# Encoder trunk on one core: the prompt's columns of x loaded first, the sample's behind the second weights

## The chip, the cores and the metric

One core of one Trainium2 chip runs the kernel. The metric is the device time of one execution in microseconds (us). The profile that is read here belongs to one such execution, and its times count from the start of that execution's span.

## The reference

A bidirectional encoder of two layers is applied to two groups of tokens with shared weights: a prompt of 512 tokens and a sample of 256, each 1024 wide, with one conditioning vector c for each group. Cut to what matters for the opening:

```
def rms_norm(x, g):
    xf = x.astype(jnp.float32)
    y = xf * lax.rsqrt(jnp.mean(xf * xf, axis=-1, keepdims=True) + EPS) * g.astype(jnp.float32)
    return y.astype(x.dtype)
...
    mod = jax.nn.silu(c) @ w_ada + b_ada
    shift, scale, gate = jnp.split(mod, 3, axis=-1)
    h = rms_norm(x, ln_g) * (1.0 + scale[:, None, :]) + shift[:, None, :]

    def cols(lo, width):
        return h @ w_in[:, lo:lo + width]

    qa = cols(COL_A_Q, A_QK_WIDTH).reshape(B, S, A_HEADS, 2, A_QK_DIM).transpose(0, 2, 3, 1, 4)
```

After this, three attention branches work on columns of `h @ w_in`, are gated, projected and merged, and a gated output projection is added to x. Nothing behind the opening is touched by the change.

## The kernel before

All 768 tokens lie along the free axis and the 1024 features in eight chunks of 128 partitions: `merged[:, k, :]` holds chunk k of x, prompt columns 0 to 511 and sample columns 512 to 767. "Half 0" is the prompt, "half 1" the sample. Matrix products are made from a high and a low part of each operand (`act_hi`, `act_lo`, `w_hi`, `w_lo`), three matmuls for one.

The order of the work is written out by hand, engine by engine; each engine takes its instructions strictly in that order and waits on semaphores. In the opening of layer 0:

- SyncE's queue issues the eight loads of x (L897), small constants, and then in a fixed order the strips `first_ada` 0 to 7 of the modulation weights (`load_first`, L894, 1 MB each), the weight pieces `PIECES[0]` to `PIECES[3]` (L1014) and further constants.
- ScalarE squares the sixteen half chunks of x (`squares`, L1449), VectorE adds them up (`add_squares`, L2017), and TensorE sums over the partitions with a matrix of ones (`mean_squares`, L1196), prompt first, then sample. `roots` on ScalarE (L1480, L1483) makes the reciprocal root.
- TensorE multiplies the strip k with silu(c) (`first_columns(k)`, L1117, into ps_pv), ScalarE copies the result (`copy_first`, L1474), TensorE turns it (`first_turn(k)`, L1130, into ps_tr), and VectorE makes shift and gain of chunk k from it (`first_gain(k)`, L2000 and L2006).
- For each half chunk VectorE makes `normed_chunk` (L2024), ScalarE adds the shift and rounds (`normed_high`, L1490, into act_hi), and VectorE makes the rest (`normed_low`, L2033, into act_lo). The order of the half chunks is `normed_in_order(0)`: prompt and sample alternate, k by k. On VectorE `normed_low` runs one place behind `normed_chunk` in this order.
- TensorE's loop `joint_tiles(0)` (matmuls at L1142) goes over k = 0 to 6 for the first four tiles of 128 prompt tokens at once. A pass k waits for the low part of prompt chunk k, multiplies tiles 0 and 1, does `first_columns(k + 2)`, tile 2, `first_turn(k + 2)` and tile 3. Then k = 7 is done for the four tiles, and after that the two sample tiles follow (L1063), which wait for the sample's low parts chunk by chunk.
- Between these, VectorE makes the low parts of the weight pieces (`low_part`, L2472), the row constants (`prepare_rows`, L1960 to L1969) and `prepare_lambda`; ScalarE makes the high parts (`high_part`, L1441).

The wait that opens a pass, and the order of a pass on VectorE, in few lines:

```
                    elif k == 4 or k == (1 if l == 0 else 0):
                        pe.wait_ge(*w_lo_ready.at(pieces_of(units[0])[k // 4]))
                    pe.wait_ge(*lo_ready.at((l, 0, k)))
...
                    if l == 0 and half == 0:
                        first_gain(k)
                    if l == 0 or n >= AHEAD:
                        normed_chunk(l, half, k)
                    if n > (AHEAD if l > 0 else 1):
                        normed_low(l, *order[n - 1])
```

Of the kernel before, what the change touches and what calls it, by code (L numbers as in the profile page):

```python
# [19 lines left out]
SEQ, DEC = 512, 256  # L20
TOK = SEQ + DEC
KC = D // P
# [195 lines left out]
def normed_in_order(l):  # L218

    if l == 0:  # L220
        return [(half, k) for k in range(KC) for half in range(2)]
    return [(half, k) for half in range(2) for k in range(KC)]


def opened(u):
# [194 lines left out]
def build(nc, x_in, c_in, w, w_gate, w_branch, w_mod, w_strip, w_first, rows, cols, ada_first, rpb, ident_in, sum_in, rope_a, rope_c, mask_c, mask_s, mask_b, lam_c, y):  # L420
    ctx = ExitStack()
    with ctx:
# [152 lines left out]
        def sem(name):  # L575
            return ctx.enter_context(nc.semaphore(name))

        def tally(name, events, unit=1):
            return Tally(sem(name), events, unit)
# [23 lines left out]
        silu_step = sem("silu_step")  # L603
        c_ready = sem("c_ready")
        x_loaded = [sem(f"x_loaded{k}") for k in range(KC)]
        c_loaded = sem("c_loaded")
        first_small_in = sem("first_small_in")
        lam_c_in = sem("lam_c_in")
# [22 lines left out]
        dot_done = tally("dot_done", DOTS)  # L631
        mod_summed = tally("mod_summed", adas)
        sq_all = tally("sq_all", halves)
        sq_added = tally("sq_added", [(l, n) for l in layers for n in range(2, 16)])
        ms_ready = tally("ms_ready", [(l, half) for l in layers for half in range(2)])
        ln_all = tally("ln_all", [(l, half) for l in layers for half in range(2)])
        rn_ready = tally("rn_ready", [(l, half) for l in layers for half in range(2)])
# [115 lines left out]

        def squared(l, n):

            return (n // 2, n % 2) if l == 0 else OUTPUTS[n]

        def last_square(l, half):
            return max(n for n in range(2 * KC) if squared(l, n)[1] == half)
# [97 lines left out]
        def _(sp):  # L857
# [36 lines left out]
                sp.dma_start(first_ada[k][:], w_first[k]).then_inc(first_in[k], 16)  # L894

            for k in range(KC):
                sp.dma_start(merged[:, k, :], x_in[:, k, :]).then_inc(x_loaded[k], 16)  # L897
            for dst, src in ((ada_b, ada_first), (sums, sum_in)):
                sp.dma_start(dst[:], src).then_inc(first_small_in, 16)
            sp.dma_start(col[:], cols[0]).then_inc(*col_in.inc(0))  # L900
# [70 lines left out]
            for p in PIECES:  # L971
                b = SLOT_OF[p]
                if p[0] == "z" and p[2:] == ("C", 2):
                    load_quarters(groups_of(p[1])[0])
                if p[0] == "o" and p[2] == 0:
                    load_groups(p[1])
                if p == PIECES[1]:
                    load_first(1)
                    sp.dma_start(row_lam[:], rows[0, 768:1024].partition_broadcast(P)).then_inc(*lam_in.inc(0))
                    sp.dma_start(row[:], rows[0, 0:768].partition_broadcast(P)).then_inc(*row_in.inc(0))  # L980
                    load_first(2)
                if p == PIECES[2]:
                    for k in range(3, KC - 2):
                        load_first(k)
                    for dst, src in ((ident, ident_in), (cos_a, rope_a)):
                        sp.dma_start(dst[:], src).then_inc(consts_in, 16)
                    for k in range(KC - 2, KC):
                        load_first(k)
                if p[0] == "q" and p[1] > 0 and p in FIRST_PIECES[p[1]][:2]:

                    sp.wait_ge(*proj_ready.at(("b", *groups_of(p[1] - 1)[-1], 3)))
                if p in PIECES[2:4]:

                    sp.wait_ge(*first_done.at(b - 2))
                if p == PIECES[4]:
                    for dst, src in ((mb_bits, mask_b), (cos_c, rope_c), (mc_bits, mask_c), (ms_bits, mask_s)):
                        sp.dma_start(dst[:], src).then_inc(later_in, 16)
                if p[0] == "q" and p[5] == 0:

                    if p[2] == "B" and p[3] > 1:  # L1000
                        load_biases(p[1], p[3] - 1)
                    if p[2:5] == ("C", 0, 0):
                        load_biases(p[1], HEADS - 1)
                before = BEFORE_IN_SLOT[p]
                if before and before[0] == "q" and before[2] == "C" and before[4:] == (0, 0):
                    for t in range(4):
                        move_values(before[1], before[3], t)
                if before:

                    sp.wait_ge(*proj_ready.at(UNITS[LAST_USE[BEFORE_IN_SLOT[p]]]))  # L1010
                if p[0] == "a":
                    sp.dma_start(w_ada[b][:], w_mod[adas.index(p)]).then_inc(*w_in[b].inc(p))
                else:
                    sp.dma_start(w_raw[b][:, 0:WIDTH[p[0]]], w[STORED[p], :, 0:WIDTH[p[0]]]).then_inc(*w_in[b].inc(p))  # L1014
                if p[0] == "q" and p[2:] == ("A", 3, 0, 1):
                    load_biases(p[1], 0)
# [41 lines left out]
        def _(pe):  # L1058
# [75 lines left out]
            def joint_tiles(l):  # L1134
# [24 lines left out]
                for k in range(KC - APART[l]):  # L1159
                    ready(k)  # L1160
                    if l == 0:
                        for u in units[:2]:
                            one(u, k)
                        if k + 2 < KC:
                            first_columns(k + 2)
                        one(units[2], k)
                        if k + 2 < KC:
                            first_turn(k + 2)
                        one(units[3], k)
                    else:  # L1170

                        for u in units[2:] + units[:2]:
                            if k == 0:
                                claim(u)
                            one(u, k)
                    if l > 0 and k == 2:
                        mean_squares(l, 1)
                if l == 0:

# [137 lines left out]
            pe.wait_ge(c_ready, 1)  # L1317
            mean_squares(0, 0)
            first_columns(0)
            mean_squares(0, 1)  # L1320

            for n, u in enumerate(UNITS):
                l = u[1]
# [103 lines left out]
        def _(act):  # L1427
# [15 lines left out]
            def squares(l, n):  # L1443
                f, half = squared(l, n)
                c0, m = COLS[half]
                if n >= 5:
                    act.wait_ge(*sq_added.at((l, n - 3)))
                dst = sq_sum[half][:] if n < 2 else sq_new[n % 3][:, 0:m]
                act.activation(dst, merged[:, f, c0:c0 + m], ACT.Square).then_inc(*sq_all.inc((l, n)))  # L1449

            def load_strip(s):
# [51 lines left out]
            def norm(l):  # L1503
                if l == 0:
                    roots(l, 0)
                    copy_first(0)
                    high_part(PIECES[0])
                for half, k in normed_in_order(l):
                    if l > 0 and half == 0 and k < AHEAD:
                        continue  # L1510
                    if (half, k) == (0, AHEAD + 2) if l > 0 else (half, k) == (1, 0):
                        roots(l, 1)
                    if l > 0 and (half, k) in ((0, AHEAD + 1), (0, KC - 1)):
                        high_part(FIRST_PIECES[l][2 if k < KC - 1 else 3])
                    normed_high(l, half, k)
                    if l == 0 and half == 0 and k + 1 < KC:
                        copy_first(k + 1)
                    if (l, half, k) == (0, 1, 1):
                        high_part(PIECES[1])
                    if (l, half, k) == (0, 1, 4):  # L1520
                        lambda_exp(0)
                    if l == 0 and half == 1 and k in (5, 6):
                        high_part(PIECES[k - 3])

            def move_high(l, n):

# [303 lines left out]
            act.dma_start(lamc[:], lam_c).then_inc(lam_c_in, 16)  # L1830
            act.wait_ge(c_loaded, 16)
            act.activation(c_silu[:], c_t[:], ACT.Exp, scale=-1.0).then_inc(silu_step, 1)
            for n in range(2 * KC):
                act.wait_ge(x_loaded[n // 2], 16)
                squares(0, n)

            for n, u in enumerate(UNITS):
# [97 lines left out]
        def _(dve):  # L1935
# [74 lines left out]
            def add_squares(l, n):  # L2010
                half = squared(l, n)[1]
                c0, m = COLS[half]
                dve.wait_ge(*sq_all.at((l, n)))
                same = [i for i in range(2, n) if squared(l, i)[1] == half]
                if same:
                    dve.wait_ge(*sq_added.at((l, same[-1])))
                dve.tensor_tensor(sq_sum[half][:], sq_sum[half][:], sq_new[n % 3][:, 0:m], ALU.add  # L2017
                                  ).then_inc(*sq_added.inc((l, n)))
# [32 lines left out]
            def norm(l):  # L2051
# [1 line left out]
                    begin_low_part()  # L2053
                order = normed_in_order(l)
                for n, (half, k) in enumerate(order):
                    if (l, half, k) == (0, 0, KC - 1):
                        low_columns(FIRST_PIECES[l][2], 0, WIDTH["q"] // 2)
                    if l == 0 and half == 0:
                        first_gain(k)
# [6 lines left out]
                        low_part(PIECES[0])  # L2066
                    if l > 0 and (half, k) == (0, AHEAD + 1):
                        finish_squares(l - 1)
                    if (l, half, k) == (0, 1, 1):
                        prepare_rows(0)  # L2070
                    if (l, half, k) == (0, 1, 2):
                        low_part(PIECES[1])
                    if (l, half, k) == (0, 1, 4):
                        prepare_lambda(0)
                    if l > 0 and (half, k) == (0, AHEAD + 1):
                        low_part(FIRST_PIECES[l][2])
# [398 lines left out]
            def low_part(p):  # L2475
                low_columns(p, 384 if p == PIECES[0] else 0, WIDTH[p[0]]).then_inc(*w_lo_ready.inc(p))

            for n in range(2, 16):
                add_squares(0, n)
            for n, u in enumerate(UNITS):  # L2480
                l = u[1]
# [253 lines left out]
```

## Time and profile before

| | before |
|---|---|
| median of 3 runs | 2323.67 us (2323.22 to 2325.91) |
| profiled execution | 2324.93 us, span 2323.1 us |
| TensorE busy | 2279.5 us, 98% of the span |
| VectorE busy | 1680.4 us, 72% |
| ScalarE busy | 1118.4 us, 48% |
| GpSimd busy | 57.0 us, 2% |
| DMA, mean over the span | 86 GB/s |

In the rows below PE is TensorE (PEld its weight loads), DVE VectorE, ACT ScalarE, SPq the queue of SyncE. A row of the chain of waits has a start, a duration and what it is. A row of the timeline has start, duration, engine, line of the kernel, operation, output and inputs, shape and count; in brackets stands the idle time ahead of it and who ended it. "x3" means three instructions merged into one row. The chain's rows are cut where one step releases the next, so they can be shorter than the instructions themselves.

### The profile page before, as it was taken

To read this page: it belongs to the slowest core of one execution; us is meant where nothing else is said; L and a number is where in the kernel's file an instruction comes from. 1 tells how busy PE (TensorE), PEld (TensorE's weight loads), DVE (VectorE), ACT (ScalarE), POOL (GpSimd) and SP (SyncE) were. 2 spreads that over 40 slices of the span, in tenths; PEclk is the share of its full clock that TensorE was granted. 3 is DMA by queue.
4 is the path that set the end of the run, shared out by engine and by line. 5 is a ranking of instruction groups with operands and counts; after the bars stand their busy time and mean duration, and the time that the engine had idled before them with its cause. 6 is when DMAs were issued, how large, how long until landed. Compare 5 with 4: busy or idle time off the path is not lost.

```text
span 2323.1 us, 41879 instructions
## 1 busy us (share of the span) xinstructions
PE 2279.5 (98%) x15260; PEld 2134.2 (92%) x15260; DVE 1680.4 (72%) x4632; ACT 1118.4 (48%) x3067; POOL 57.0 (2%) x103
## 2 busy tenths in 40 slices
PE   7999999999999999999999999999999999999999
PEld 5888989999998999999888899899999989999998
DVE  7898888777765666676578867777877656576772
ACT  5667565444444443334356765754444354343440
POOL 0000110000000000000001002100000000000000
PEclk9999999999999999999999999999999999999999
DMA  7311321111113233221521121121111223333223
GB/s 284 117 55 53 126 80 60 59 57 60 56 58 110 76 123 119 92 98 62 171 80 35 43 75 44 58 83 60 56 57 36 83 88 112 106 113 97 87 91 118
DMA packets 77179, 199.76 MB, mean 86 GB/s; under 512 B 12080, under 2 KB 33200, under 8 KB 74544
## 3 DMA queue, kind: packets, MB, share of 16 engines
q1 hardware_dynamic: 58512, 162.43, 20.5%
q10 hardware_dynamic: 18464, 34.66, 4.2%
q8 instruction: 123, 2.02, 0.4%
q14 instruction: 80, 0.66, 0.1%
HBM read 176.07 MB, written 18.88 MB: 84 GB/s over the span
## 4 chain that ended last, share of the span: by engine, by line
PE 83%; DVE 9%; ACT 4%; issue 3%; DMA 2%; SPq 0%; ACTq 0%; DVEq 0%
PE ps_proj L1063 51%; PE ps_score L1107 10%; PE ps_pt L1107 8%; PE ps_pt L1256 2%; PE ps_score L1240 2%; PE ps_score L1224 1%; PE ps_pv L1292 1%; PE ps_pv L1273 1%; DVE top L2162 1%; DMA y_part<-parked 1%; PE ps_tr L1307 1%; PE ps_tr L1308 1%; PE ps_pv L1286 1%; ACT probs L1684 1%; ACT act_hi L1531 1%
## 5 line engine op out<-in xcount | busy, mean ns | idle before, releaser
L1063 PE MATMUL ps_proj<-w_hi,act_hi 128*128 128x384 f32 x1824 | 633.2, 347 | 3.5 <-ACT act_hi L1531 2.3
L1063 PE MATMUL ps_proj<-w_hi,act_lo 128*128 128x384 f32 x1824 | 612.6, 336 | 0.0
L1063 PE MATMUL ps_proj<-w_lo,act_hi 128*128 128x384 f32 x1824 | 612.3, 336 | 0.0
L1063 PEld LDWEIGHTS ps_proj<-w_hi,act_hi 128*128 128x128 f32 x1824 | 343.1, 188 | 8.7 <-ACT act_hi L1531 6.0
L1063 PEld LDWEIGHTS ps_proj<-w_lo,act_hi 128*128 128x128 f32 x1824 | 343.6, 188 | 0.0
L1063 PEld LDWEIGHTS ps_proj<-w_hi,act_lo 128*128 128x128 f32 x1824 | 342.8, 188 | 0.0
L2091 DVE TENSOR_REDUCE ssq<-square 128x2 f32<-128x256 f32 (+1 forms) x228 | 95.4, 418 | 185.0 <-ACT square L1629 183.9
L1629 ACT ACTIVATE square<-ps_proj 128x256 f32<-128x256 f32 x228 | 88.1, 386 | 257.5 <-PE ps_proj L1063 257.4
L2472 DVE TENSOR_TENSOR w_lo<-w_raw,w_hi 128x1536 fp32r<-128x1536 f32 (+3 forms) x105 | 169.1, 1611 | 21.0 <-ACT w_hi L1441 20.3
L1441 ACT ACTIVATE w_hi<-w_raw 128x1536 fp32r<-128x1536 f32 (+2 forms) x104 | 144.2, 1386 | 43.8 <-DMA w_raw<-in_w 20.4
L2380 DVE TENSOR_TENSOR s_lo<-s_raw,s_hi 128x512 fp32r<-128x512 f32 x224 | 150.5, 684 | 1.8
L1787 ACT ACTIVATE s_hi<-s_raw 128x512 fp32r<-128x512 f32 x224 | 130.6, 619 | 14.0 <-DVE s_raw L2370 13.9
L1651 ACT ACTIVATE rstd_ln<-ssq,eps 128x2 f32<-128x2 f32 (+1 forms) x240 | 71.4, 298 | 126.5 <-DVE ssq L2091 126.5
L1107 PE MATMUL ps_score<-act_hi,s_hi 128*128 128x384 f32 x384 | 128.9, 336 | 0.0
L1107 PE MATMUL ps_score<-act_hi,s_lo 128*128 128x384 f32 x384 | 128.4, 334 | 0.0
L1063 PE MATMUL ps_proj<-yz_hi,wb_hi 128*128 128x384 f32 x384 | 128.4, 334 | 0.0
L1107 PE MATMUL ps_score<-act_lo,s_hi 128*128 128x384 f32 x384 | 128.4, 334 | 0.0
L1063 PE MATMUL ps_proj<-yz_hi,wb_lo 128*128 128x384 f32 x384 | 128.3, 334 | 0.0
L1063 PE MATMUL ps_proj<-yz_lo,wb_hi 128*128 128x384 f32 x384 | 128.3, 334 | 0.0
L1737 ACT ACTIVATE kept<-ps_score 128x384 f32<-128x384 f32 x64 | 31.4, 490 | 181.7 <-PE ps_score L1107 163.4
L2142 DVE TENSOR_TENSOR qk<-turned,newton 128x256 f32<-128x256 f32 x192 | 82.2, 428 | 26.0 <-PE ps_tr L1308 2.1
L2097 DVE TENSOR_TENSOR gained<-ps_proj,row 128x256 f32<-128x256 f32 x232 | 96.3, 415 | 0.7 <-ACT qkv L1634 0.5
(264 smaller groups left out, 5078.6 us busy)
## 6 DMA issues: line engine op xcount, KB each, us to landing
w_raw<-in_w SPq DMA_DIRECT2D x80, 768.0 KB, 5.6
s_raw<-in_w_gate SPq DMA_DIRECT2D x96, 256.0 KB, 3.2
w_raw<-in_w SPq DMA_DIRECT2D x24, 512.0 KB, 3.6
wb_raw<-in_w_branch SPq DMA_DIRECT2D x24, 512.0 KB, 3.7
w_ada<-in_w_mod SPq DMA_DIRECT2D x6, 1536.0 KB, 7.6
first_ada<-in_w_first SPq DMA_DIRECT2D x8, 1024.0 KB, 13.0
w<-in_w_gate SPq DMA_DIRECT2D x32, 256.0 KB, 3.8
strip<-in_w_strip ACTq DMA_DIRECT2D x15, 512.0 KB, 3.7
```

The source lines that it names most:

```text
L1063: op = pe.matmul(out, sta[s](k), mov[m](k), start=(k == 0 and n == 0), stop=(k == chunks - 1 and n == 2))
L1107: op = pe.matmul(sum_bank(u), (s_hi, s_lo)[s][i][:, k, :], moved_in(x, m)[:, k, :], start=opens and k == 0 and n == 0, stop=k == HK - 1 an ...
L1240: op = pe.matmul(ps_score[:, c0:c0 + keys], q, k, start=True, stop=True)
L1441: act.activation(w_hi[b][:, c0:n], w_raw[b][:, c0:n], ACT.Copy).then_inc(*w_hi_ready.inc(p))
L1629: act.activation(square[:], made(u, 0, 256), ACT.Square).then_inc(*sq_ready.inc(u))
L1651: act.activation(rstd_ln[:, 0:segs], squares_of(u), ACT.Ln, bias=eps[:], scale=1.0 / d).then_inc(*ln_ready.inc(u))
L1787: act.activation(s_hi[i][:], s_raw[i][:], ACT.Copy).then_inc(*s_hi_ready.inc((g, c)))
L2091: dve.tensor_reduce(squares_of(u), square[:].rearrange("p (s d) -> p s d", s=segs), AX.X, ALU.add).then_inc(*ssq_ready.inc(u))
L2097: dve.tensor_tensor(gained[:], made(u, 0, 256), gains, ALU.mult).then_inc(*dve_read.inc(u))
L2142: dve.tensor_tensor(qk[:].rearrange("p (s d) -> p s d", s=segs), src[:].rearrange("p (s d) -> p s d", s=segs), r, ALU.mult).then_inc(*qk_r ...
L2380: dve.tensor_tensor(s_lo[i][:], s_raw[i][:], s_hi[i][:].bitcast(F32), ALU.subtract).then_inc(*s_lo_ready.inc((g, c)))
L2472: return dve.tensor_tensor(w_lo[b][:, c0:c1], w_raw[b][:, c0:c1], w_hi[b][:, c0:c1].bitcast(F32), ALU.subtract)
```

## The change

The eight loads of x at the head of SyncE's queue take only the prompt's columns. The sample's columns come in one DMA, which is issued behind `PIECES[1]` and ahead of `first_ada` 3. ScalarE squares the prompt's eight chunks at the start, and the sample's eight in two groups of four, behind `copy_first(3)` and behind `copy_first(4)`, after a wait for the new semaphore; VectorE's adds move with them. TensorE's sum of the sample's squares moves from ahead of `joint_tiles` to the end of its pass k = 3. The order of the normed half chunks becomes six of the prompt, and then the rest mixed. Weight parts, row constants and lambda are attached to other places of that order.

```diff
 def normed_in_order(l):
 
     if l == 0:
-        return [(half, k) for k in range(KC) for half in range(2)]
+        late = [(1, 0), (1, 1), (0, 6), (1, 2), (1, 3), (0, 7), (1, 4), (1, 5), (1, 6), (1, 7)]
+        return [(0, k) for k in range(6)] + late
     return [(half, k) for half in range(2) for k in range(KC)]
+
+def first_squares(l):
+
+    return (0, KC) if l == 0 else (0, 1)
...
-            return (n // 2, n % 2) if l == 0 else OUTPUTS[n]
+            return (n % KC, n // KC) if l == 0 else OUTPUTS[n]
...
-                sp.dma_start(merged[:, k, :], x_in[:, k, :]).then_inc(x_loaded[k], 16)
+                sp.dma_start(merged[:, k, 0:SEQ], x_in[:, k, 0:SEQ]).then_inc(x_loaded[k], 16)
...
                 if p == PIECES[2]:
+                    sp.dma_start(merged[:, :, SEQ:TOK], x_in[:, :, SEQ:TOK]).then_inc(x_sample_in, 16)
                     for k in range(3, KC - 2):
                         load_first(k)
...
-                    if l > 0 and k == 2:
+                    if k == (3 if l == 0 else 2):
                         mean_squares(l, 1)
...
             mean_squares(0, 0)
             first_columns(0)
-            mean_squares(0, 1)
...
-                if n >= 5:
+                if n >= 3 and n - 3 not in first_squares(l):
                     act.wait_ge(*sq_added.at((l, n - 3)))
-                dst = sq_sum[half][:] if n < 2 else sq_new[n % 3][:, 0:m]
+                dst = sq_sum[half][:] if n in first_squares(l) else sq_new[n % 3][:, 0:m]
...
                     if l == 0 and half == 0 and k + 1 < KC:
                         copy_first(k + 1)
-                    if (l, half, k) == (0, 1, 1):
+                    if (l, half, k) == (0, 0, 1):
                         high_part(PIECES[1])
-                    if (l, half, k) == (0, 1, 4):
+                    if (l, half) == (0, 0) and k in (2, 3):
+                        act.wait_ge(x_sample_in, 16)
+                        for n in range(4 * k, 4 * k + 4):
+                            squares(0, n)
+                    if (l, half, k) == (0, 0, 4):
                         lambda_exp(0)
-                    if l == 0 and half == 1 and k in (5, 6):
-                        high_part(PIECES[k - 3])
+                    if l == 0 and half == 0 and k >= 6:
+                        high_part(PIECES[k - 4])
...
-            for n in range(2 * KC):
-                act.wait_ge(x_loaded[n // 2], 16)
+            for n in range(KC):
+                act.wait_ge(x_loaded[n], 16)
                 squares(0, n)
...
-                    if (l, half, k) == (0, 0, KC - 1):
+                    if (l, half, k) == (0, 1, 4):
                         low_columns(FIRST_PIECES[l][2], 0, WIDTH["q"] // 2)
...
-                    if (l, half, k) == (0, 1, 1):
+                    if (l, half) == (0, 0) and k in (2, 3):
+                        for i in range(max(4 * k, KC + 1), 4 * k + 4):
+                            add_squares(0, i)
+                    if (l, half, k) == (0, 0, 2):
+                        low_part(PIECES[1])
+                    if (l, half, k) == (0, 0, 3):
                         prepare_rows(0)
-                    if (l, half, k) == (0, 1, 2):
-                        low_part(PIECES[1])
-                    if (l, half, k) == (0, 1, 4):
+                    if (l, half, k) == (0, 0, 5):
                         prepare_lambda(0)
...
-            for n in range(2, 16):
+            for n in range(1, KC):
                 add_squares(0, n)
```

## Rows read from the trace of the kernel before

**Rows 1.** The page: busy time of each engine, share of the span, instructions.

```profile
PE 2279.5 (98%) x15260; PEld 2134.2 (92%) x15260; DVE 1680.4 (72%) x4632; ACT 1118.4 (48%) x3067; POOL 57.0 (2%) x103
```

**Rows 2.** The chain of waits, 0 to 52 us: start, duration, what.

```profile
4.08 8.05 DMA merged<-in_x_in
...
13.66 2.04 PE ps_pt L1196 x2
15.70 1.87 PE ps_pv L1117 x16
17.57 1.15 PE ps_pt L1196 x2
...
22.75 2.13 PE ps_proj L1142 x6
...
27.40 0.46 PE ps_tr L1130 x4
...
28.48 1.04 PE ps_proj L1142 x6
29.53 1.00 PE ps_pv L1117 x16
30.53 0.72 PE ps_score L1142 x3
31.25 0.45 PE ps_tr L1130 x4
31.70 0.63 PE ps_score L1142 x3
...
50.28 1.30 PE ps_proj L1142 x6
```

**Rows 3.** DMAs issued at 7.62 us: operation, count, KB, us to landing.

```profile
first_ada<-in_w_first SPq DMA_DIRECT2D x1, 1024.0 KB, 11.6
```

**Rows 4.** Windows of 10 us: length, engines busy, granted clock, DMA share, GB/s.

```profile
10.00:20.00 10.00, 6.34 (x32) 3.05 (x36) 4.79 (x12) 6.03 (x12) 0.00 (x0) 1.00 1.04 408
...
70.00:80.00 10.00, 6.89 (x31) 5.19 (x29) 8.65 (x29) 6.38 (x28) 0.00 (x0) 0.83 0.74 302
```

**Rows 5.** Timeline of VectorE in the opening.

```profile
12.36 0.42 DVE L2017 TENSOR_TENSOR sq_sum_s<-sq_sum_s,sq_new 128x256 f32<-128x256 f32 x1
...
26.36 0.28 DVE L1960 TENSOR_TENSOR lam_prod<-row_lam 128x128 f32<-128x128 f32 x1
...
27.89 0.16 DVE L2000 TENSOR_TENSOR mod<-ps_tr,ada_b 128x4 f32<-128x4 f32 x1 [0.24 <-PE ps_tr L1130]
...
28.29 0.75 DVE L2024 SCALAR_TENSOR_TENSOR normed<-merged,gain,rstd_all 128x512 f32<-128x512 f32 x1
28.96 0.48 DVE L2033 SCALAR_TENSOR_TENSOR act_lo<-normed,mod,act_hi 128x256 fp32r<-128x256 f32 x1
...
29.83 0.75 DVE L2033 SCALAR_TENSOR_TENSOR act_lo<-normed,mod,act_hi 128x512 fp32r<-128x512 f32 x1
30.50 1.75 DVE L2472 TENSOR_TENSOR w_lo<-w_raw,w_hi 128x1536 fp32r<-128x1536 f32 x1
...
50.44 2.62 DVE L2472 TENSOR_TENSOR w_lo<-w_raw,w_hi 128x768 fp32r<-128x768 f32 x2
...
54.97 0.42 DVE L2142 TENSOR_TENSOR qk<-turned,newton 128x256 f32<-128x256 f32 x1
```

**Rows 6.** Timeline of ScalarE in the opening.

```profile
5.22 0.40 ACT L1449 ACTIVATE sq_sum_s<-merged 128x256 f32<-128x256 f32 x1
5.52 1.93 ACT L1449 ACTIVATE sq_new<-merged 128x512 f32<-128x512 f32 x4
...
21.58 0.47 ACT L1480 ACTIVATE rstd_all<-ps_pt,eps 128x256 f32<-128x256 f32 x1
...
30.66 0.39 ACT L1474 ACTIVATE first_row<-ps_pv 128x256 f32<-128x256 f32 x1 [0.86 <-PE ps_pv L1117]
```

**Rows 7.** Timeline of TensorE: the transpose of the first tile's qk.

```profile
56.63 0.27 PE L1307 MATMUL ps_tr<-ident,qk 128*128 128x128 f32 x1
```

More of the change, by code:

```diff
@@ L605, in build @@
         x_loaded = [sem(f"x_loaded{k}") for k in range(KC)]
+        x_sample_in = sem("x_sample_in")
         c_loaded = sem("c_loaded")
@@ L633, in build @@
         sq_all = tally("sq_all", halves)
-        sq_added = tally("sq_added", [(l, n) for l in layers for n in range(2, 16)])
+        sq_added = tally("sq_added", [(l, n) for l in layers for n in range(16) if n not in first_squares(l)])
         ms_ready = tally("ms_ready", [(l, half) for l in layers for half in range(2)])
@@ L2013, in add_squares @@
                 dve.wait_ge(*sq_all.at((l, n)))
-                same = [i for i in range(2, n) if squared(l, i)[1] == half]
+                same = [i for i in range(n) if i not in first_squares(l) and squared(l, i)[1] == half]
                 if same:
```

## The prediction

> **What bounds the kernel now.** I read the busy shares first: TensorE is busy for 98% of the span [rows 1], so a shift of the opening is not taken back later by an engine with time to spare; what the opening gains or loses stands in the span. Then I read the chain of waits through the opening [rows 2], in which the reader should see three parts. Up to 13.66 us everything waits for x: the last chunk is issued at 4.08 and lands 8.05 later, at 12.13. From 13.66 to 22.75 TensorE does the two sums of squares (2.04 and 1.15), the first two column products and their turns. From 28.48 the loop over k of the first four tiles is paced by TensorE itself: 1.04 (tiles 0 and 1), 1.00 (`first_columns(k+2)`), 0.72 (tile 2), 0.45 (`first_turn(k+2)`), 0.63 (tile 3), so 3.85 us a pass. The last block, k = 7, starts at 50.28. VectorE's own timeline [rows 5] shows why TensorE is not kept waiting there: behind the turn of chunk 2 it does gain (27.89), normed prompt chunk (28.29), the sample's pieces, and the prompt's low part at 29.83, done at 30.58, when TensorE still has 1.7 us of pass k = 1 before it (28.48 + 3.85 = 32.33).
>
> **Head start.** The loads of x shrink from 3.15 to 2.10 MB in front of everything. At 408 GB/s [rows 4] 1.05 MB are 2.6 us. The second first_ada strip, issued at 7.62, landed 11.6 later, at 19.2 [rows 3]; it would land at 16.6. The other leg moves as well: x complete at 9.5, the prompt's sum of squares at 11.1 instead of 13.66, the first column product at 13.1 instead of 15.70, and the sample's sum (1.15) is gone from between [rows 2]. Both legs meet at the second turn, so I take 2.5 us: pass k = 0 starts at 20.25 instead of 22.75. Bounds: 2.1 if the shorter rows of x move a sixth more slowly, 3.6 if the 1.15 counted in full on top. The sample's single DMA stands behind the second weights, so the bytes ahead of the fourth strip are the same as before and it comes no later; the sample lands at about 25.5 (a strip's 1.05 MB take 2.6) and is wanted at about 30, so ScalarE's new wait for it costs nothing; behind it would stand `normed_high(0, 3)`. If rows of a quarter of the length doubled its 2.6 us, the fourth strip would come that much later and cost up to the same 2.6.
>
> **What the new order does to the loop.** `normed_low` runs one place behind in the order. Before, the place after (0, k) was (1, k), which waits for nothing new, so the prompt's low part of k was made right after it. Now the place after (0, k) is (0, k+1), which opens with `first_gain(k+1)`, and this waits for the turn of k+1. That turn is issued in pass k-1, after which TensorE has one tile left before it asks for the low part of k. So each of the passes 1 to 4 starts only after: turn done, two small operations (0.03 after it, 27.89 to 28.29: 0.40), normed 0.75, low part 0.75 [rows 5], and 0.13 to hand it over (as from the column product's end at 30.53 to its copy at 30.66 [rows 2, 6]): 2.05 us. The turn of chunk 2 ended at 27.86 [rows 2], 5.11 after pass 0 began; now at 25.36, and pass 1 starts at 27.41, against 28.48 before: 1.1 of the 2.5 us are left.
>
> On VectorE the adds of the sample's squares, `low_part(PIECES[1])` and `prepare_rows` now stand behind the low part of k-1 and ahead of the gain of k+1, hence on this path. The squares stand on ScalarE behind `copy_first(3)` and `copy_first(4)`, which wait for TensorE's column product of the same pass. A sample square is 0.40 (0.30 from one start to the next, 5.22 to 5.52), a copy 0.39 with 0.13 ahead of it [rows 6], an add 0.42, a whole low part 1.75, and the row work 1.29 (26.36 to 27.65, the 0.24 us of idle before 27.89) [rows 5].
> - Pass 1 to pass 2: 1.04 + 1.00 (to the end of the column product) + 0.52 (copy) + 1.30 (four squares) + 0.47 (last add) + 1.75 (low part) + 2.05 = 8.1.
> - Pass 2 to 3: 1.04 + 1.00 + 0.52 + 1.30 + 0.47 + 1.29 (row work) + 2.05 = 7.7.
> - Pass 3 to 4: 1.04 + 1.00 + 0.72 + 0.45 + 2.05 = 5.3. The sample's sum of squares comes behind tile 3 in this pass; 0.63 + at most 1.15 lie within the 2.05, so it costs nothing; without that cover it costs 0.6 to 1.15.
> - Pass 4 to 5: the low part of 5 stands behind the sample's first normed chunk, which waits for the sample's root: 1.04 + 1.00 + 0.52 + 0.9 (two root steps of up to 0.47 [rows 6]) + 0.48 + 0.75 + 0.13 = 4.8.
> - Pass 5 to the block of k = 7: VectorE alone. Eight sample operations of 0.48, 3.8; two gains 0.8; four prompt operations 0.67 apart (29.83 to 30.50), 2.7; half a low part 0.9; and a wait for ScalarE, whose `high_part(PIECES[2])` now stands ahead of the sample's chunks 2 and 3 (0 to 1.75, the length of a low part of the same weights; I take 0.5, since VectorE has other work for most of it) [rows 5]: 8.7.
>
> The sum: 27.41 + 8.1 + 7.7 + 5.3 + 4.8 + 8.7 = 62.0, against 50.28: 11.7 later.
>
> **Two more terms.** After pass 1 TensorE stands idle for about 4 us (its 3.85 of work in a pass of 8.1), after pass 2 for nearly as long. What a pause does is read from 70 to 80 us: busy 6.89 of 10 us and a granted clock of 0.83 [rows 4], part of it at 1.2 GHz. In the opening the granted clock reads 1.00 [rows 4], so there I take the level from like rows: at the lower one six matmuls of a pass take 2.13 instead of 1.04 and a column product 1.87 instead of 1.00 [rows 2]. If one pass pays this ahead of its copy, that is 1.09 + 0.87 = 1.95. Bounds: 0 (no pass) to 6.4 (passes 2, 3 and 4). I take one pass, as the pause is longer than the idle in that row. Then the tail: behind the low part of 7 VectorE had 2.62 us of weights to finish before the first tile's rope [rows 5]; now six more sample operations come first (0.42 to 0.48 each), so it is 2.6 later. The first tile's qk was done at 55.39, its transpose on TensorE stood at 56.63 [rows 5, 7]: 1.2 of cover, so 1.4 go through (bounds 0 to 2.6).
>
> Sum: +11.7 + 1.95 + 1.4 = +15.1 us. Against the profiled execution that is 2324.93 + 15.1 (span 2323.1, 1.8 around it); that execution was 1.3 above the median of the runs, so on the median: 2323.67 + 15.1 = 2338.8.
>
> **Rivals.**
> 1. The loop stays paced by TensorE: its copies, sums and low parts hide, as most of VectorE's work in the loop does now (3.85 a pass). Then only the head start shows: 2323.67 - 2.5 = 2321.2, no change that can be told. It decides at one place: whether the low part of k is out before TensorE has done pass k-1. For it: the present slack of 1.7 us. Against it: VectorE runs in program order, and the order written in the diff puts the gain of k+1 ahead. 6%; a further 2% for a larger gain, which no row supports, as the whole of x's path is worth 3.6 at most.
> 2. TensorE stays at 1.2 GHz through passes 2 to 4: 1.95 becomes 6.4 (two of 1.95, and 2.5 in pass 3, where tile 2 and the turn count too, estimated by the same ratio), 2343.3. For it: each of these passes has a pause. Against it: pass 0 got its clock back within about 4 us of work, at 24.8 to 28.5. 13%. The Trainium skill (TensorE: Matmul & The Clock Gate, "HAM oscillation") describes this: bursts of matmuls shorter than the waits between them fall back to the half clock at every burst. The row of 70 to 80 agrees that a pause lowers the clock, and does not tell whether it repeats.
> 3. No loss of clock and a tail that is hidden: +11.7, 2335.4. 13%.
> That the change doesn't do what it says (x not earlier, since the queue serves later loads too) would cost the head start, +2.5, 2341.3, and is in the range.
>
> **How the numbers follow.** Forecast 66%, rivals 2 and 3 13% each, all slower; rival 1 6%, faster 2%. A measurement of this kernel tells about 0.2%, 4.6 us. The range takes in the bounds: +10.8 (rival 3 with a head start of 3.4) to +21.3 (the clock's 6.4 and most of a late fourth strip), 2334.5 to 2345.0. Slower 0.92, same 0.06, faster 0.02.
>
> **What would show it.** In the changed trace: x complete near 9.5 and the prompt's sum of squares near 11; pass 0 near 20; TensorE idle before pass 2 and pass 3 about 4 us each, its releaser VectorE's low part; gaps of over 1 us before the other passes; the sample's squares behind `copy_first`; k = 7 near 62 to 65; the rest as before, shifted. It is wrong if the low part of k ends before the turn of k+1, if the passes follow each other by about 4 us, or if the stretch from 80 us on takes back part of the shift.

## The result and the profile after

| | before | after |
|---|---|---|
| time, median (lowest to highest), us | 2323.44 (2322.41 to 2325.91), 6 runs | 2343.60 (2341.91 to 2344.82), 6 runs |
| ratio, 95% interval | | 1.0086 [1.0073, 1.0098] |
| profiled execution: time, span, us | 2324.93, 2323.1 | 2344.75, 2343.0 |
| pass k = 0, pass k = 1, block k = 7 start at, us | 22.75, 28.48, 50.28 [rows 2] | 20.87, 28.06, 68.77 |
| first transpose of the first tile's qk, us | 56.63 [rows 7] | 76.68 |

The changed kernel is slower by 0.86%, 20.2 us; 15.1 were forecast, and the time lies near the upper end of the range (2334.5 to 2345.0). The loss lies in the opening: the first transpose comes 20.05 us later and the span is 19.9 longer. So the place to read is the chain of waits from the second strip to pass 4 (start, duration, what), to be read against [rows 2]:

```profile
6.91 10.85 DMA first_ada<-in_w_first
...
17.80 1.59 PE ps_pv L1125 x16
...
20.87 2.13 PE ps_proj L1150 x6
23.00 1.87 PE ps_pv L1125 x16
...
28.06 1.90 PE ps_proj L1150 x6
29.96 1.91 PE ps_pv L1125 x16
...
32.23 0.41 ACT sq_sum_s L1456
...
37.10 0.76 DVE act_lo L2044
37.90 2.29 PE ps_proj L1150 x6
40.19 1.91 PE ps_pv L1125 x16
42.46 0.42 ACT sq_new L1456
...
47.90 2.29 PE ps_proj L1150 x6
50.19 1.86 PE ps_pv L1125 x16
52.05 0.90 PE ps_score L1150 x3
52.95 0.35 PE ps_tr L1138 x4
...
55.28 1.28 PE ps_proj L1150 x6
56.57 1.05 PE ps_pv L1125 x16
```

Two things are to be seen. First, the chain no longer stays on TensorE: behind the column products (`ps_pv`) of passes 1 and 2 it goes over to ScalarE's copy and squares and to VectorE's adds, weight part or row work, and gain; behind the turns of passes 0 and 3 it goes straight to the gain; each time it comes back at `act_lo`. Second, the durations on TensorE itself have grown: six matmuls of a pass take 1.90 to 2.29 us and a column product 1.86 to 1.91 in passes 1, 2 and 3, where they took 1.04 and 1.00 [rows 2].

TensorE's timeline shows the waits with their releaser (start, duration, instruction, then in brackets the idle time before it and what ended it). These are the first matmuls of passes 1 to 5 and of the block of k = 7:

```profile
28.06 0.41 PE L1150 MATMUL ps_proj<-w_hi,act_hi 128*128 128x384 f32 x1 [1.36 <-DVE act_lo L2044]
...
37.90 0.69 PE L1150 MATMUL ps_proj<-w_hi,act_hi 128*128 128x384 f32 x1 [4.28 <-DVE act_lo L2044]
...
47.90 0.69 PE L1150 MATMUL ps_proj<-w_hi,act_hi 128*128 128x384 f32 x1 [4.03 <-DVE act_lo L2044]
...
55.28 0.41 PE L1150 MATMUL ps_proj<-w_hi,act_hi 128*128 128x384 f32 x1 [0.93 <-DVE act_lo L2044]
...
60.13 0.44 PE L1150 MATMUL ps_proj<-w_hi,act_hi 128*128 128x384 f32 x1 [0.75 <-DVE act_lo L2044]
...
68.77 0.41 PE L1150 MATMUL ps_proj<-w_hi,act_hi 128*128 128x384 f32 x1 [2.44 <-DVE act_lo L2044]
```

VectorE, which releases them, was itself waiting (its timeline, against [rows 5]):

```profile
32.98 1.49 DVE L2028 TENSOR_TENSOR sq_sum_s<-sq_sum_s,sq_new 128x256 f32<-128x256 f32 x3 [5.06 <-ACT sq_new L1456]
34.38 1.75 DVE L2486 TENSOR_TENSOR w_lo<-w_raw,w_hi 128x1536 fp32r<-128x1536 f32 x1
...
37.10 0.74 DVE L2044 SCALAR_TENSOR_TENSOR act_lo<-normed,mod,act_hi 128x512 fp32r<-128x512 f32 x1
...
42.91 2.01 DVE L2028 TENSOR_TENSOR sq_sum_s<-sq_sum_s,sq_new 128x256 f32<-128x256 f32 x4 [5.06 <-ACT sq_new L1456]
```

It is a ring: TensorE waits for the low part of k; VectorE makes that behind the gain of k+1, and the gain stands behind the adds of the sample's squares; ScalarE makes those squares behind the copy that waits for TensorE's column product of the pass before. For 5.06 us in each of two passes VectorE had nothing that it could do.

The windows (length, busy TensorE, weight loads, VectorE, ScalarE and GpSimd, granted clock, DMA share, GB/s), against [rows 4]:

```profile
20.00:30.00 10.00, 8.64 (x46) 6.18 (x50) 3.39 (x8) 3.20 (x4) 0.00 (x0) 0.67 1.04 403
30.00:40.00 10.00, 5.72 (x32) 3.71 (x32) 4.59 (x8) 2.33 (x6) 0.00 (x0) 0.67 1.02 414
40.00:50.00 10.00, 5.97 (x33) 3.82 (x32) 4.55 (x16) 2.33 (x6) 0.00 (x0) 0.67 0.41 160
...
500.00:1000.00 500.00, 497.90 (x3495) 478.29 (x3495) 341.93 (x937) 211.51 (x516) 0.00 (x0) 1.00 0.24 83
```

And the same three windows of the kernel before:

```profile
20.00:30.00 10.00, 9.50 (x66) 6.22 (x62) 8.83 (x24) 5.90 (x10) 0.00 (x0) 1.00 1.02 423
30.00:40.00 10.00, 10.00 (x87) 7.44 (x80) 7.97 (x19) 3.88 (x9) 0.00 (x0) 1.00 1.01 412
40.00:50.00 10.00, 9.84 (x77) 7.49 (x75) 8.31 (x18) 7.00 (x10) 0.00 (x0) 1.00 0.32 122
```

The granted clock is 0.67 in three windows in a row; before, it read 1.00 in each of them. The first of the three does not compare, though: it holds the start of pass 0, which ran at the lower rate in both kernels (six matmuls in 2.13 us), and the record of the kernel before shows 1.00 there all the same. What is new in it is the fall in pass 1: 0.62 from 28 to 30 us. The row from 500 us on is for the rest of the kernel. The same stretch of the kernel before lies 20 us earlier and looks alike:

```profile
480.00:980.00 500.00, 498.02 (x3497) 478.48 (x3496) 340.99 (x935) 211.37 (x516) 0.00 (x0) 1.00 0.25 83
```

So nothing is taken back behind the opening, as the busy share led one to expect: 98% before [rows 1], and after:

```profile
PE 2286.6 (98%) x15260; PEld 2137.5 (91%) x15260; DVE 1681.8 (72%) x4632; ACT 1117.7 (48%) x3067; POOL 56.5 (2%) x103
```

### The profile page after: what moved, and what is told of

It reads as the page before. It is cut to its first block, busy times and chain, and to the rows that moved or that the text cites. A ratio compares the mean times of both kernels' runs of the same rounds, so it can differ in the third digit from the quotient of the medians.

```text
span 2343.0 us, 41875 instructions
## 1 busy us (share of the span) xinstructions
PE 2286.6 (98%) x15260; PEld 2137.5 (91%) x15260; DVE 1681.8 (72%) x4632; ACT 1117.7 (48%) x3067; POOL 56.5 (2%) x103
## 4 chain that ended last, share of the span: by engine, by line
PE 82%; DVE 9%; ACT 4%; issue 3%; DMA 2%; SPq 0%; ACTq 0%; DVEq 0%
PE ps_proj L1071 50%; PE ps_score L1115 10%; PE ps_pt L1115 8%; PE ps_pt L1264 2%; PE ps_score L1248 2%; PE ps_score L1232 1%; PE ps_pv L1300 1%; PE ps_pv L1281 1%; DVE top L2176 1%; DMA y_part<-parked 1%; PE ps_tr L1315 1%; PE ps_tr L1316 1%; PE ps_pv L1294 1%; ACT probs L1695 1%; ACT act_hi L1542 1%
```

## The experiments

The theory: the loss is the new order's ring (each pass waits for the next chunk's turn, and the sample's work is on that way), plus a clock that falls in the pauses. The rivals: the late squares alone, the clock alone, or the sample's load. Times are medians with the ratio to the kernel before beside the same runs. The timed executions of one kernel lie 1 to 5 us apart, and the profiled one is the lowest of them in E1, E2, E3 and E6, while that of the changed kernel is 1.2 above its median, so that a step read from spans and one read from ratios can differ by 2 or 3 us; both are given.

**E2: the order alone.** The kernel before, with its loads, squares and sums, and only the new order of chunks; the pieces of weights and the row work hang where the changed kernel has them.

```diff
-        return [(half, k) for k in range(KC) for half in range(2)]
+        late = [(1, 0), (1, 1), (0, 6), (1, 2), (1, 3), (0, 7), (1, 4), (1, 5), (1, 6), (1, 7)]
+        return [(0, k) for k in range(6)] + late
```

> The kernel before with the new order of half chunks alone (and the weight, row and lambda pieces hung on it as in the changed kernel); x is loaded whole, and all squares and sums stand at the front as before. Theory A: every pass from 1 on still waits for the turn of the next chunk, 2.05 us behind it. Pass 0 at 22.7, pass 1 near 30, then 5.3 a pass, 4.8 from 4 to 5, 8.7 to k = 7: near 59.4 instead of 50.3, so +9 to +11, 2332.5 to 2334.5 us. Theory B (squares, adds and the late load carry the loss): +3 or less, under 2327 us.

Measured: 2337.70 us (2335.70 to 2339.31), 1.0056 [1.0042, 1.0069]; span 2333.9, 10.8 longer than before. The median lies 3.2 above the range that I gave; the span agrees with its +9 to +11, and the block of k = 7 starts at 59.93 (59.4 expected). TensorE's timeline of E2:

```profile
28.44 0.41 PE L1148 MATMUL ps_proj<-w_hi,act_hi 128*128 128x384 f32 x1 [1.36 <-DVE act_lo L2039]
...
33.79 0.44 PE L1148 MATMUL ps_proj<-w_hi,act_hi 128*128 128x384 f32 x1 [1.26 <-DVE act_lo L2039]
...
67.76 0.33 PE L1313 MATMUL ps_tr<-ident,qk 128*128 128x128 f32 x1 [1.32 <-DVE qk L2148]
```

The chain of waits of E2 gives the durations in a pass:

```profile
28.44 1.28 PE ps_proj L1148 x6
29.72 1.00 PE ps_pv L1123 x16
...
44.66 1.84 PE ps_proj L1148 x6
46.50 1.91 PE ps_pv L1123 x16
```

The passes begin at 28.44, 33.79, 39.18 and 44.66, 5.35 to 5.48 apart, where TensorE has 3.85 of work [rows 2]; the prediction had 5.3 for a pass with nothing but the gating in it. So the order by itself costs over half of the loss, with x and the squares as they were. Some 1.4 us of it are the clock: in pass 4 it fell (1.84 and 1.91), and pass 5 begins 6.27 later, where the changed kernel takes 4.85 at the upper clock. The row of 28.44 also shows that a pass behind a wait takes 1.28 instead of 1.04 at the upper clock.

**E3: no pauses for the clock.** The changed kernel, with extra matmuls (into a PSUM tile that is overwritten before it is used) behind tile 3 in the passes that are followed by a wait.

```diff
+                    if l == 0:
+                        for _ in range({0: 6, 1: 22, 2: 22, 3: 4, 6: 14}.get(k, 0)):
+                            pe.matmul(ps_pt[:, 0:384], act_hi[:, slot_of("A", 0, 0), 0:P], w_hi[slots[0]][:, 0:384],
+                                      start=True, stop=True)
```

> The changed kernel with matmuls of no use put on TensorE where it waits in the loop (6, 22, 22, 4 and 14 of them behind tile 3 of passes 0, 1, 2, 3 and 6, into a PSUM bank that is free then); nothing else is changed and the output is the same. They keep TensorE busy and do no work. Theory C (some 6 us of the loss are the half clock, because TensorE pauses before passes 1, 2, 3 and 7): passes 2 and 3 run six matmuls in 1.04 and not 2.13 us and the column product in 1.00 and not 1.87, two passes of 1.95 and a part of the other two are saved, 4 to 7 us: 2336.5 to 2339.5. Theory D (the clock is beside the path, the excess over the forecast has another cause): 2343 us, or slower by the added matmuls.

Measured: 2340.39 us (2339.83 to 2340.95), 1.0068 [1.0054, 1.0081]; span 2338.0, 5.0 shorter than that of the changed kernel; first transpose at 70.71, 6.0 earlier, of which 0.7 is an earlier start of pass 0. The median is 0.9 above the range that I gave. Two windows of E3:

```profile
30.00:40.00 10.00, 9.53 (x66) 8.06 (x65) 5.45 (x11) 3.75 (x11) 0.00 (x0) 1.00 1.02 415
40.00:50.00 10.00, 9.54 (x63) 7.86 (x62) 5.73 (x21) 1.92 (x4) 0.00 (x0) 1.00 0.43 166
```

TensorE's timeline of E3:

```profile
35.77 0.44 PE L1150 MATMUL ps_proj<-w_hi,act_hi 128*128 128x384 f32 x1 [0.47 <-DVE act_lo L2048]
...
43.92 0.44 PE L1150 MATMUL ps_proj<-w_hi,act_hi 128*128 128x384 f32 x1 [0.22 <-DVE act_lo L2048]
...
70.71 0.33 PE L1319 MATMUL ps_tr<-ident,qk 128*128 128x128 f32 x1 [1.34 <-DVE qk L2160]
```

With work in the pauses the clock reads 1.00, the wait for the low part is still there (0.47 and 0.22 after the extra matmuls), and the passes come 8.54, 8.15 and 5.48 after each other instead of 9.84, 10.00 and 7.38: 5.05 us less for passes 1 to 3. That is the price of the clock in the loop. In the timed runs it is 0.18%, about 4.2 us, with intervals that overlap a little; the trace is the stronger witness. The remaining 14.9 us of longer span stand without any loss of clock in the loop, so the clock alone falls as a rival.

**E1: the low part first.** The changed kernel, with the prompt's low part of k made right behind its normed chunk, ahead of what waits for the turn of k+1.

```diff
-                    if n > (AHEAD if l > 0 else 1):
+                    if n > (AHEAD if l > 0 else 1) and (l > 0 or order[n - 1][0] == 1):
                         normed_low(l, *order[n - 1])
+                    if l == 0 and half == 0:
+                        normed_low(l, half, k)
                     if l == 0 and n == 0:
-                        normed_low(l, half, k)
                         low_part(PIECES[0])
```

> The changed kernel with one edit: in layer 0 the low part of a prompt chunk k is made right behind its normed chunk, ahead of the gain of k+1. Theory A (the low part stands behind the turn of the next chunk, and behind the sample's adds and the weight part hung on that place): the waits of TensorE before passes 1 to 4 go (1.4, 4.3, 4.0 and 0.9 us in the changed kernel), and with them its half clock there. What is left: 1.9 us of head start, about 1 us before pass 3 where adds and row work still delay gain 3, 0.6 for the sample's sum inside the loop, and up to 3 at k = 7 and behind it. I expect 2324 to 2328 us, 16 to 19 us less than the changed kernel. Theory B (the squares and adds inside the loop cost it, wherever the low part stands): 2338 us or more.

Measured: 2335.86 us (2333.61 to 2337.78), 1.0050 [1.0036, 1.0064]; span 2331.8, 11.2 shorter than the changed kernel's, 8.7 longer than before. The waits ahead of passes 1 to 6 are gone, but I had expected to be within a few us of the kernel before, and missed. TensorE's timeline of E1 shows what became late next:

```profile
28.72 1.07 PE L1125 MATMUL ps_pv<-first_ada,c_wide 128*32 128x256 f32 x16 [1.46 <-DMA first_ada<-in_w_first]
...
36.23 0.61 PE L1138 MATMUL ps_tr<-sums,first_row 128*128 128x2 f32 x4 [1.88 <-ACT first_row L1481]
...
55.70 0.41 PE L1150 MATMUL ps_proj<-w_hi,act_hi 128*128 128x384 f32 x1 [1.63 <-DVE act_lo L2044]
...
65.07 0.48 PE L1315 MATMUL ps_tr<-ident,qk 128*128 128x128 f32 x1 [2.85 <-DVE qk L2157]
```

And ScalarE's timeline of E1, around the wait of 36.23:

```profile
35.19 0.72 ACT L1497 ACTIVATE act_hi<-normed,mod 128x512 fp32r<-128x512 f32 x1 [3.66 <-DVE normed L2035]
35.81 0.36 ACT L1481 ACTIVATE first_row<-ps_pv 128x256 f32<-128x256 f32 x1
```

At 28.72 the column product of pass 1 has waited for the fourth strip: it begins 0.8 earlier than before (29.53 [rows 2]), and that is all that is left there of the head start. At 36.23 the turn waits for a copy, which stands on ScalarE behind a normed chunk, whose gain stands on VectorE behind the sample's adds and 1.75 us of weights: the late squares cost something even where no low part waits for them. Behind this wait of 1.88 the clock fell again (the column product of pass 3 takes 1.94), so the half clock did not go with the old waits, as I had expected. The last two rows are VectorE's crowding by the sample's chunks at the end.

**E5: E2 with the low part first.** The edit of E1 made on E2; it separates the gating from what the order moves to the end.

```diff
-                    if n > (AHEAD if l > 0 else 1):
+                    if n > (AHEAD if l > 0 else 1) and (l > 0 or order[n - 1][0] == 1):
...
-                    if l == 0 and n == 0:
+                    if l == 0 and half == 0:
                         normed_low(l, half, k)
+                    if l == 0 and n == 0:
```

> The kernel before with the new order of half chunks alone, as in e2_order_alone, and the low part of a prompt chunk right behind its normed chunk, as in e1_low_first. It takes the waits for the turns out of e2_order_alone, and the late squares out of e1_low_first. Theory A: passes near 3.85 us up to pass 4; what is left is that seven sample chunks are crowded behind chunk 5, so k = 7 and the first rope come late: +4 to +6, 2327.5 to 2331 us. The rest of e1_low_first's loss is then the late squares and adds. If it comes out like e1_low_first (+11), the crowding is the whole rest and the late squares cost nothing.

Measured: 2330.46 us (2327.82 to 2332.84), 1.0026 [1.0017, 1.0036]; span 2327.6, 4.5 longer than before and 6.3 shorter than E2. The loop is TensorE's again, 3.85 a pass, and TensorE's timeline of E5 has two waits of more than half a microsecond left from 22 us on:

```profile
51.01 0.41 PE L1148 MATMUL ps_proj<-w_hi,act_hi 128*128 128x384 f32 x1 [1.66 <-DVE act_lo L2039]
...
60.36 0.33 PE L1313 MATMUL ps_tr<-ident,qk 128*128 128x128 f32 x1 [2.87 <-DVE qk L2149]
```

Both stand behind the sample's normed chunks, which the new order puts in the last passes: 1.66 + 2.87 = 4.53 us. At the first transpose 3.7 of it show, as pass 0 happened to begin 0.7 earlier than before; that the span is 4.5 longer means that 0.8 more was lost behind it, and the runs don't show where. So by the spans 6.3 of E2's 10.8 are the gating, with the 1.4 of the clock in its pass 4, and 4.5 are the crowding. The weight parts and the row work hang here where the change put them, and cost nothing in the loop by themselves. E1, which is E5 with the change's loads, late squares and sum, is 4.2 longer by span and 0.24% by ratio: that is the price of the late squares and adds and of the clock behind them, net of the head start.

**E4: the prompt first in the loads, the chunks spread.** x's prompt columns are loaded first as in the change, but the chunks of the sample alternate with the prompt's from pass 0 on, two places late; the sample's squares, adds and sum are done by the end of pass 0, and low parts of the prompt don't wait for a later turn.

```diff
-        late = [(1, 0), (1, 1), (0, 6), (1, 2), (1, 3), (0, 7), (1, 4), (1, 5), (1, 6), (1, 7)]
-        return [(0, k) for k in range(6)] + late
+        return [(0, 0), (0, 1)] + [c for k in range(6) for c in ((0, k + 2), (1, k))] + [(1, 6), (1, 7)]
...
+                    sp.dma_start(merged[:, :, SEQ:TOK], x_in[:, :, SEQ:TOK]).then_inc(x_sample_in, 16)
...
+                    load_first(3)
...
-                    if k == (3 if l == 0 else 2):
+                    if k == (0 if l == 0 else 2):
...
+                    if (l, n) == (0, 1):
+                        for i in range(9, 12):
+                            add_squares(0, i)
+                        normed_low(0, 0, 1)
+                        for i in range(12, 16):
+                            add_squares(0, i)
+                    if n > 2:
```

> The change rebuilt so that nothing new stands ahead of a prompt chunk's low part: prompt columns first; the sample's DMA behind strip 1, and strip 3 ahead of the second weights; the sample's squares on ScalarE behind the copies and high parts of chunks 0 and 1, their adds on VectorE in the 4 us in which it waits for turn 2; the sample's sum behind pass 0, its root behind the high part of chunk 2; from chunk 2 on a sample chunk follows each prompt chunk (two places late), so the low part of prompt chunk k no longer waits for the turn of k+1. Theory A (only the order made the loss): passes of 3.85 us again, k = 7 near 49 us, head start of 1 to 2 us kept up to there, partly given back behind it, since two sample chunks come after the last prompt chunk: 2321.5 to 2325 us, not to be told from the kernel before. Theory B (squares and adds inside the loop cost by themselves): 2328 us or more.

Measured: 2326.76 us (2325.64 to 2327.90), 1.0009 [1.0001, 1.0018]; span 2324.3, 1.2 longer than before. That is above the range that I gave and below the rival's 2328, and it is less than the 0.2% that a measurement of this kernel tells. From pass 1 on the passes are 3.85 apart, but the head start is gone. TensorE's timeline of E4:

```profile
24.53 1.94 PE L1125 MATMUL ps_pv<-first_ada,c_wide 128*32 128x256 f32 x16 [1.25 <-DMA first_ada<-in_w_first]
...
58.85 0.33 PE L1315 MATMUL ps_tr<-ident,qk 128*128 128x128 f32 x1 [0.54 <-DVE qk L2164]
```

The third strip lands at 24.49, so pass 0 can't go on sooner; before, its column product began at 24.88 (22.75 + 2.13 [rows 2]). This is E4's own order of loads. The sample's DMA, issued at 7.35, now stands ahead of the third strip, and the timeline of SyncE's queue shows a load behind it whose issue took 4.70 us:

```profile
8.08 4.70 SPq L986 DMA_DIRECT2D row_lam<-in_rows  x1
...
13.31 2.45 SPq L900 DMA_DIRECT2D first_ada<-in_w_first  x2
```

So the third strip is issued at 13.31, and in the changed kernel at 8.61, where its column product (23.00) did not wait. An order that spreads the chunks and keeps the sample's load behind the third strip was not run, so E4 does not show that an earlier x is worth nothing. Behind the strip the rest of pass 0 runs at the lower clock, by its durations (tile 2 takes 1.26, against 0.72 [rows 2]; the granted clock reads 1.00 there), and the sample's sum of squares (0.80) stands in it, so pass 1 starts at 30.34. Of the six kernels this one comes closest to the kernel before; none beats it.

**E6: the sample's load early.** The changed kernel with the sample's DMA issued right behind the prompt's eight, so that its squares can't be late for lack of data.

```diff
+            sp.dma_start(merged[:, :, SEQ:TOK], x_in[:, :, SEQ:TOK]).then_inc(x_sample_in, 16)
...
-                    sp.dma_start(merged[:, :, SEQ:TOK], x_in[:, :, SEQ:TOK]).then_inc(x_sample_in, 16)
```

> The changed kernel with one edit: the sample's DMA is issued directly behind the prompt's eight loads, ahead of the constants and of strip 0, so all strips but the fourth and later land 2.5 us later. Theory A: pass 0 starts 1.5 to 2.5 us later and everything behind it moves with it, since every pass hangs on the turn before it: 2345 to 2346. If the head start is worth nothing (the loop waits for something else anyway): 2343.6.

Measured: 2347.62 us (2344.95 to 2348.76), 1.0103 [1.0087, 1.0118]; span 2343.1. The median is above both values that I gave. Pass 0 starts at 23.74, 2.9 later than in the changed kernel, as the strips now come behind the sample; the waits ahead of passes 1 to 3 are the same (1.36, 4.27, 4.04). So the sample's late load is not what makes its squares late; their place in ScalarE's order is. By the profile the loss is 1.3 us at k = 7 and nothing in the span, since pass 1 ran at the upper clock (six matmuls in 1.28) and passes 2 and 3 in part; by the timed runs it is some 4 us, with intervals that overlap a little. How much it costs stays open between these.

The spans, as steps: +4.5 (E5: the sample's chunks at the end), +10.8 (E2: and the gating, with 1.4 of clock), +14.9 (E3: and the late squares and adds on the gated way, net of the head start), +19.9 (the change: and the clock). By the ratios the same four are +0.26%, +0.56%, +0.68% and +0.86%.

## Why the prediction came out as it did

The waits were the ones that were forecast. One term, the clock, was much too small, and two smaller ones were off, so that the sum was 4.8 us short on the profiled execution (+15.1 against +19.9). Step by step:

| step | forecast, us | measured, us |
|---|---|---|
| pass 0 starts | 20.25 | 20.87 |
| pass 0 to 1 | 7.16 | 7.19 |
| pass 1 to 2 | 8.1 | 9.84 |
| pass 2 to 3 | 7.7 | 10.00 |
| pass 3 to 4 | 5.3 | 7.38 |
| pass 4 to 5 | 4.8 | 4.85 |
| pass 5 to the block of k = 7 | 8.7 | 8.64 |
| clock, as a term of its own | 1.95 | in the rows above |
| block of k = 7 to the first transpose, more than before | 1.4 | 1.56 |

- **The gating.** As forecast: each pass waits for the low part that stands behind the next turn's gain. E2 gives 5.35 to 5.48 for a pass with that alone (5.3), and where the clock was up again in the changed kernel (4 to 5, 5 to 7) the steps agree to 0.06.
- **The squares, the weights and the row work on the gated way.** As forecast in place and size: in E3, at the upper clock, passes 1 to 2 and 2 to 3 take 8.54 and 8.15, against 8.1 and 7.7.
- **The clock is the term that was mis-sized.** The prediction let one pass pay, 1.95, with bounds of 0 to 6.4. Three paid. At the upper clock behind a wait, E2's matmuls and column product take 1.28 + 1.00; here pass 1 took 1.90 + 1.91, 1.5 more, pass 2 2.29 + 1.91, 1.9 more, and pass 3 another 1.9 with its tile 2 and its turn: 5.3, and 5.05 by E3. The choice rested on pass 0, which got its clock back within 4 us of work; what I left out is that the next pause of 4 us comes right behind it, so that the following pass starts low again, and that the 1.36 us ahead of pass 1 could do it too. The second rival had this (6.4, 2343.3), though it put it in passes 2 to 4; it was 1 to 3. In passes 2 and 3 each burst began at the lower clock, had the upper one back within its tile 2 (matmuls 0.17 apart from 42.32 and 52.43 on), and then waited again. The Trainium skill (TensorE: Matmul & The Clock Gate, "HAM oscillation"), named beside that rival, describes such a falling back at every burst, for bursts shorter than the waits; the trace agrees on the repetition, and goes beyond it on the lengths, as these bursts of 6.0 and 6.5 us were longer than the waits of 4.28 and 4.03.
- **A pass behind a wait starts more slowly.** Not in the sum: the six matmuls take 1.28 to 1.31 instead of 1.04 even at the upper clock (E2, E3). In passes 1 to 3 that is 0.75.
- **The head start.** 2.5 forecast, 1.9 here, as the second strip landed at 17.76 and not at 16.6; 0.65 of the miss at pass 1. With the same opening the six matmuls of pass 0 began 0.35 earlier in E1 and 0.70 earlier in E3, so 2.5 is within the scatter of this start.
- **The tail.** The size was right and the place not. E2 and E3 do wait 1.32 and 1.34 for the first qk (1.4 forecast). The changed kernel doesn't: its block of k = 7 fell to the lower clock too (1.71 + 1.92, against 1.30 + 1.05), and this 1.3 lies beside the wait that it replaces.
- **The covers.** The sample landed at 26.8 and was wanted at 32.23 (25.5 and 30 forecast). Its sum of squares (53.76, 0.59 long) lies in the wait ahead of pass 4. The rest of the kernel is shifted as a whole. All three as forecast. Two of the signs that were named did not show: k = 7 came at 68.77 and not at 62 to 65, which is the clock again, and the gaps ahead of passes 4 and 5 were 0.93 and 0.75, and none ahead of pass 6, instead of over 1 us.

Together: 15.1, + 3.35 for the clock (5.3 - 1.95), + 0.75 for the slow starts and + 0.65 for the head start make 19.85, against 19.9 measured. The median of 2343.6 is next to the second rival's 2343.3, but that is in part chance, since some 30% of the miss (1.4 of 4.75) is not the clock.

The first rival, a loop still paced by TensorE, fell at the place where it was to be decided: the low part of k did not end before the turn of k+1. E5 shows that with one line moved, and the squares at the front, the passes follow each other by 3.85; E1 shows that with the late squares they don't all do so even then. Neither is as fast as the kernel before.

## What to carry to other kernels

Where an operation is deferred by "one place" in an engine's order, a new order changes what stands at that place: look up what the new neighbour waits for, because the deferred operation and everything queued behind it now wait for that as well. A faster start is worth only what the next input allows (here strips of 1.05 MB that land one behind the other at some 400 GB/s; of E1's 2.2 us of head start, 0.8 were left when the fourth had landed), so follow the second and third load before crediting the first. And cost a pause on TensorE twice, once as idle time and once as a lower clock in each burst that follows, if pauses repeat.

## What was not expected of the hardware

- The clock fell in pass after pass, behind idle times of 1.36, 4.28 and 4.03 us: 0.62 from 28 to 30 us, and 0.67 in the windows of 30 to 40 and 40 to 50 us. It fell inside pass 1 (first matmuls 0.17 apart, from 28.48 on 0.32 apart).
- It is not settled by the length of one pause. Behind 1.36 us pass 1 fell in the changed kernel and held in E2 and E6 (1.28 each); in E2 pass 4 fell behind the same 1.36 (1.84 and 1.91). What tips it was not tried.
- Of the 6.0 us by which E3 was ahead at the first transpose, 1.0 was lost again by the end of the span; its granted clock reads 0.93 and 0.90 from 80 to 100 us, where the changed kernel has 1.00 and 0.83, which is the same loss in sum. So the clock does not explain it, and the cause stays open.
